# A four-mixer stack and two sandwich-normed layers on one core: in the six post norms Pool adds the scaled tile to the residual while DVE scales the next one

## The chip, the cores and the metric

The kernel runs on 1 core of one Trainium2 chip. The metric is the device time of one execution in microseconds, the median of several runs. Its engines are called by the names of the profile: PE (TensorE, matmuls), DVE (VectorE), ACT (ScalarE), POOL or Pool (GpSimd) and SP (SyncE, here the queue of the weight DMAs). Each has its own instruction stream; they are tied together by semaphores only.

## The reference, cut to what matters

A sequence of 512 tokens with 1024 features goes through four layers with pre-norms (conv, fox, gdn, swa mixers, each `x = x + mixer(rms_norm(x))`), a final norm, and then two layers of a second kind, in which what a sublayer gives is normed again ahead of the residual. The change sits in the second part:

```python
for i in range(DEPTH_2):                      # 2 layers: hgrn2 mixer, mla mixer
    a = rms_norm_2(h, pre_mix_norm[i])
    m = mixer(a)
    h = h + rms_norm_2(m, post_mix_norm[i])
    f = squared_relu_mlp(rms_norm_2(h, pre_mlp_norm[i]), w_mlp_in[i], w_mlp_out[i])
    h = h + rms_norm_2(f, post_mlp_norm[i])
    e = p[i] @ w_ple_proj[i]
    g = sigmoid(h @ w_ple_gate[i])
    h = h + rms_norm_2(g * e, ple_norm[i])
```

Three post norms in each of two layers are six: hg, mlp0, ple0, mla, mlp1, ple1.

## The kernel before, in words

Everything is held with features on the 128 partitions and the 512 tokens along the free dimension: the residual `K.X` and the sublayer's result `K.M` are eight tiles (DT = 8) of 128x512 f32 each. All matrix products are "jobs" of one 128x1024 weight tile, 391 of them, in one fixed order. A product is exact to nearly f32 by splitting both factors in a high and a low part: SP loads a weight tile into one of four slots, ACT writes its high part (`weight_high`, L337), Pool the rest (`weight_low`, L344), and PE runs three matmuls for each of the eight chunks (L388 to L390, or L939 to L941 where the tiles of the activations come one by one). Weights are prepared three jobs ahead (AHEAD = 3). Pool's program is little else than the 391 weight subtractions in order, in the GDN stage with three additional operations a head (L1296 to L1301).

Activations are split in the same way: DVE writes a tile, ACT copies it to the high part, DVE subtracts (`split_low`, L418). `opening` runs the first two jobs of a stage tile by tile, waiting for each tile's low part, so that PE can begin with the first tile.

A post norm is `post_pe`, `post_act` and `post_dve`. ACT squares the tiles of M, PE sums them over features with a matmul of ones, ACT makes `rstd` by logarithm and exponential (L457, L459). Then DVE, for each tile k, scales M by the norm's weight and rstd (L1895) and adds the result to the residual (L1899), with the scaling of tile k+1 put ahead of the addition of tile k, so that the wait for the scaled tile costs little. Each addition counts up the semaphore `x_ready`. In the two MLP posts (mlp0, mlp1) what follows is the gate product of the PLE sublayer, which reads the residual itself: ACT copies each tile of X to its high part as soon as it is added (L2298), and DVE's low part of tile k-2 is put into the same loop (`split`). In the other posts the next stage starts with a pre-norm over X: ACT squares each tile as it is added (L433), PE sums, ACT makes the next rstd, DVE scales and splits (L487, L418). In the MLP stages (behind hg and mla) DVE clears M first (eight memsets, L2234). `post_dve` ends with a wait for all eight additions. Behind the last post (ple1) DVE releases SP, which stores X.

Pool takes no part in the post norms. Its next weight subtraction hangs on ACT's high part of the weight, and that on PE's being done with the slot.

Of the kernel before, what the change touches and what calls it, by code (L numbers as in the profile page):

```python
# [18 lines left out]
ALU = mybir.AluOpType  # L19
# [6 lines left out]
DT = D // P  # L26
# [3 lines left out]
AHEAD = SLOTS - 1  # L30
CH = 64
NCH = S // CH
H8 = 8
# [87 lines left out]
FIRST_JOB = {}  # L121
# [4 lines left out]
PADDED_JOBS = N_JOBS + AHEAD  # L126
# [69 lines left out]
def at(buf, i, n=None):  # L196

    return buf[:, bass.ds(i, 1), :].rearrange("p a n -> p (a n)")


def hybrid_stack(nc, weights, x_t, p_t, consts, masks, params, positions, positions_2, sinks, out):
    const_cols = {}
    n = 0
# [7 lines left out]
    with ctx:  # L211
# [5 lines left out]
        def sem(name):  # L217
            if name not in sems:
                sems[name] = ctx.enter_context(nc.semaphore(name))
            return sems[name]  # L220

        K = Names()
# [37 lines left out]
        @block.sync  # L260
        def _(sync):
            sync.dma_start(K.const[:, :], consts).then_inc(sem("constants_in"), 16)
            sync.dma_start(K.param[:, :], params).then_inc(sem("constants_in"), 16)
            sync.dma_start(K.sinks[:, :], sinks[None, :].broadcast_to([P, 16])).then_inc(sem("constants_in"), 16)
            sync.dma_start(K.root[:, 0:2 * P], masks).then_inc(sem("masks_in"), 16)

            def fill(r, j):
                sync.wait_ge(K.job_sems["low"], j + 1)
                sync.dma_start(K.raw[:, r, :], weights[bass.ds(j, 1)].rearrange("a p n -> p (a n)")) \
                    .then_inc(K.job_sems["raw"][r], 16)  # L270

            with sync.Fori(0, PADDED_JOBS // SLOTS) as i:
                for r in range(SLOTS):
                    fill(r, i * SLOTS + r)
            for r in range(PADDED_JOBS % SLOTS):
                fill(r, PADDED_JOBS // SLOTS * SLOTS + r)
            sync.wait_ge(sem("finished"), 1)
            sync.dma_start(out.rearrange("(t p) s -> p t s", p=P), K.X[:, :, :]).then_inc(sem("stored"), 16)
            sync.wait_ge(sem("stored"), 16)

        @block.gpsimd
        def _(pool):
            pool.sem_inc(K.job_sems["low"], SLOTS)
            pool.dma_start(K.X[:, :, :], x_t.rearrange("(t p) s -> p t s", p=P)).then_inc(sem("x_in"), 16)

            e = Names()
            e.eng, e.K = pool, K
            weights_low(e, 0, FIRST_JOB["gdn"] + AHEAD + 3)
            gdn_pool(e)
            weights_low(e, FIRST_JOB["gdn"] + AHEAD + 4 * H8, PADDED_JOBS)  # L290

        @block.scalar
        def _(act):
# [46 lines left out]
def weight_low(e, c, i=None):  # L340

    K, s, off = e.K, c % SLOTS, 0 if i is None else i
    e.eng.wait_ge(K.job_sems["high"], off * SLOTS + c + 1)
    K.nc.gpsimd.tensor_tensor(K.w_lo[:, s, :], K.raw[:, s, :], K.w_hi[:, s, :].bitcast(F32),  # L344
                              ALU.subtract).then_inc(K.job_sems["low"], 1)


def weights_low(e, first, end):

    trips = (end - first) // SLOTS  # L350
    with e.eng.Fori(0, trips) as i:
        for r in range(SLOTS):
            weight_low(e, first + r, i)
    for c in range(first + trips * SLOTS, end):
        weight_low(e, c)
# [59 lines left out]
def split_low(e, stage, k, tile, src):  # L415

    e.eng.wait_ge(e.K.sem("split_high_done"), FIRST_SPLIT[stage] + k + 1)
    e.K.nc.vector.tensor_tensor(at(e.K.act_lo, tile), src, at(e.K.act_hi, tile).bitcast(F32),  # L418
                                ALU.subtract).then_inc(e.K.sem("split_done"), 1)
# [18 lines left out]
def stat_tensor(e, stage):  # L438

    K, (n, _) = e.K, STAT_SIZE[stage]  # L440
    if STAT_NO[stage]:
        e.eng.wait_ge(K.sem("rstd_ready"), STAT_NO[stage])
    if stage in SUMMED:
        e.eng.wait_ge(K.sem("square_used"), FIRST_SQUARE[stage] + n)
        K.nc.tensor.matmul(K.ps[STAT_BANK][:, :], K.c("ones")[:, 0:P], K.root[:, :], start=True, stop=True) \
            .then_inc(K.sem("sum_ready"), 1)
        return
    for k in range(n):
        t = FIRST_SQUARE[stage] + k
        e.eng.wait_ge(K.sem("square_ready"), t + 1)  # L450
        K.nc.tensor.matmul(K.ps[STAT_BANK][:, :], K.c("ones")[:, 0:P], K.sq[:, t % 2, :],  # L451
                           start=k == 0, stop=k == n - 1).then_inc(K.sem("square_used"), 1)
# [20 lines left out]
def stat_vector(e, stage):  # L473

    e.eng.wait_ge(e.K.sem("rstd_ready"), STAT_NO[stage] + 1)
# [810 lines left out]
def gdn_pool(e):  # L1286

    K, b, nc, c0 = e.K, gdn_buffers(e.K), e.K.nc, FIRST_JOB["gdn"]
    tt = nc.gpsimd.tensor_tensor

    def head(i, more):
        for r in range(4 if more else 1):
            weight_low(e, c0 + 3 + AHEAD + r, i)
        e.eng.wait_ge(K.sem("gdn_o_rstd"), i + 1)
        e.eng.wait_ge(K.sem("gdn_o_free"), i + 2)
        tt(b.o, b.o, b.r, ALU.mult).then_inc(K.sem("gdn_scaled"), 1)  # L1296
        e.eng.wait_ge(K.sem("gdn_z"), i + 1)
        e.eng.wait_ge(K.sem("gdn_scaled"), i + 1)
        tt(b.o, b.o, b.z, ALU.mult).then_inc(K.sem("y_done"), 1)
        e.eng.wait_ge(K.sem("split_high_done"), i + FIRST_SPLIT["gdn_y"] + 1)  # L1300
        tt(at(K.act_lo, i + DT), b.o, at(K.act_hi, i + DT).bitcast(F32), ALU.subtract).then_inc(K.sem("split_done"), 1)  # L1301

    with e.eng.Fori(0, H8 - 1) as i:
        head(i, True)
    head(H8 - 1, False)
# [571 lines left out]
                add_square(e, SUMMED_BY[phase], i, r)  # L1877


def post_pe(e, step):  # L1880
    stat_tensor(e, step + "_post")

# [6 lines left out]
def post_dve(e, step, weight, col0, split=None):  # L1889

    K, v = e.K, e.K.nc.vector
    stat_vector(e, step + "_post")
    for k in range(DT + 1):
        if k < DT:
            e.steps.step(v.scalar_tensor_tensor(K.M[:, k, :], K.M[:, k, :], K.col(weight, col0 + k), K.rstd[:, :],  # L1895
                                                ALU.mult, ALU.mult))
        if k:
            e.eng.wait_ge(e.steps.sem, e.steps.base + e.steps.k - (1 if k < DT else 0))
            v.tensor_tensor(K.X[:, k - 1, :], K.X[:, k - 1, :], K.M[:, k - 1, :], ALU.add).then_inc(K.sem("x_ready"), 1)  # L1899
        if split and k > 1:  # L1900
            split_low(e, split, k - 2, k - 2, K.X[:, k - 2, :])
    if split:
        split_low(e, split, DT - 1, DT - 1, K.X[:, DT - 1, :])
    e.eng.wait_ge(K.sem("x_ready"), X_DONE[step])


# [14 lines left out]
def hg_pe(e):  # L1921
# [74 lines left out]
    with e.eng.Fori(0, DT // SLOTS) as i:  # L1996
        for r in range(SLOTS):
            job(e, c0 + r, i)
    out_pe(e, "hg_out", "hg_y")
    post_pe(e, "hg")  # L2000


# [69 lines left out]
def hg_dve(e):  # L2072
# [92 lines left out]
    with e.eng.Fori(0, DT // SLOTS) as i:  # L2165
        for r in range(SLOTS):
# [4 lines left out]
            y_pair_vector(e, "hg_y", t)  # L2171
    out_m_dve(e, "hg_out", "hg")
    post_dve(e, "hg", "post_mix_norm_2", 0)


# [8 lines left out]
def mlp_pe(e, name):  # L2184
    c0 = FIRST_JOB[name]
    prenorm_pe(e, name, c0)

    def second(q):
        with e.eng.Fori(0, TRIP) as i:
            for r in range(SLOTS):  # L2190
                if r == 0:
                    job_with_waits(e, c0 + DT, q * 2 * TRIP + i, B_TILES, name + "_y", q * DT)
                else:
                    job(e, c0 + DT + r, q * 2 * TRIP + i, B_TILES)

    for r in range(2, DT):
        job(e, c0 + r)
    second(0)
    with e.eng.Fori(0, 3) as n:
        with e.eng.Fori(0, TRIP) as i:  # L2200
            for r in range(SLOTS):
                job(e, c0 + r, n * 2 * TRIP + i + 2 * TRIP)
        second(n + 1)
    post_pe(e, name)
# [25 lines left out]
def mlp_dve(e, name, layer):  # L2230
# [6 lines left out]
    with e.eng.Fori(0, 4) as q:  # L2237
# [13 lines left out]
        with e.eng.Fori(0, TRIP) as i:  # L2251
            for r in range(SLOTS):
# [7 lines left out]
                e.eng.wait_ge(K.sem("m_ready"), m_before + 1)  # L2260
                release(e, c0 + DT + r)
    post_dve(e, name, "post_mlp_norm_2", layer * DT, f"ple{layer}_h")


# [8 lines left out]
def ple_pe(e, name):  # L2273
    ring = Ring(e, "ple_aux", (4, 5, 6, 7), PLE_USES)
    c0 = FIRST_JOB[name + "_gate"]
    opening(e, c0, name + "_h")
    for r in range(2, DT):
        job(e, c0 + r)
    c0 = FIRST_JOB[name + "_proj"]
    split_wait(e, name + "_p", 2)  # L2280
    for k in range(2):
        job_start(e, c0 + k)
        for t, use in enumerate(PLE_USES):
            ring.claim(use, NTH_PLE[name] * 2 + k)
            ring.written(product(e, c0 + k, ring.bank(use)[:, :], B_TILES[:2], 2 * t))
        e.eng.wait_ge(ring.ready, (NTH_PLE[name] * 2 + k + 1) * len(PLE_USES))
        e.eng.sem_inc(e.K.job_sems["done"], 1)
    ring.wait_read("e3", NTH_PLE[name] * 2 + 1)
    post_pe(e, name)
# [473 lines left out]
```

## Time and profile before

| | us |
|---|---|
| median of 3 runs | 3296.98 (3295.8 to 3298.36) |
| the profiled execution | 3297.06 |
| its span, first to last instruction | 3295.1 |
| PE busy | 3008.9 (91%) |
| DVE busy | 1290.9 (39%) |
| ACT busy | 1261.6 (38%) |
| POOL busy | 974.3 (30%) |
| DVE, scaling in the six posts (L1895) | 35.3, 48 of 747 ns |
| DVE, addition in the six posts (L1899) | 32.5, 48 of 685 ns |
| Pool, weight subtractions (L344) | 942.1, 391 of 2411 ns |

Busy shares are averages over stages with different limits. PE's matmuls are pipelined and their ends are modelled, so two that follow each other overlap in the profile; the distance of their starts tells their pace. The duration of an instruction that waits for something other than a semaphore, a port of the memory for example, holds that wait.

### The profile page before, as it was taken

How to read it: one execution, taken by the hardware profiler on the slowest of the kernel's cores; microseconds unless marked ns; L12 is line 12 of the kernel's file. 1: busy time of each engine (PE TensorE's matmuls, PEld its weight loads, DVE VectorE, ACT ScalarE, POOL GpSimd, SP SyncE). 2: the span in 40 equal slices, each digit the busy share in tenths (PEclk: the TensorE clock that was granted, in tenths of full speed). 3: DMA queues.
4: the chain of work that ended last, by engine and by line, in shares of the span. 5: the costliest groups of instructions: out<-in, count | busy, mean ns of one | idle time of the engine just before them, and what ended most of it. 6: DMA issues, size and time to landing. Idle time of an engine off the chain costs nothing.

```text
span 3295.1 us, 42567 instructions
## 1 busy us (share of the span) xinstructions
PE 3008.9 (91%) x14200; PEld 2261.3 (69%) x14200; DVE 1290.9 (39%) x2359; ACT 1261.6 (38%) x1879; POOL 974.3 (30%) x420
## 2 busy tenths in 40 slices
PE   6999999699998898899989899998789999899997
PEld 5776776566767676677768688875544645688875
DVE  3233222576665574443342411122544243411132
ACT  4334332344442453454444422234433233422233
POOL 3443232222222223221213344432211212244432
PEclk9999999799997899898889999999899999999998
DMA  4232121111111212111102233322110201233321
GB/s 137 92 93 72 62 64 59 50 52 39 39 50 50 64 58 71 52 44 38 45 26 77 64 96 98 99 84 64 61 32 26 64 26 39 70 96 96 95 83 64
DMA packets 59504, 213.30 MB, mean 65 GB/s; under 512 B 6560, under 2 KB 6944, under 8 KB 59424
## 3 DMA queue, kind: packets, MB, share of 16 engines
q1 hardware_dynamic: 57920, 208.43, 20.3%
q0 software_dynamic: 528, 2.10, 0.2%
q10 hardware_dynamic: 976, 1.70, 0.2%
q8 instruction: 51, 0.84, 0.1%
q14 instruction: 29, 0.24, 0.0%
HBM read 210.11 MB, written 2.10 MB: 64 GB/s over the span
## 4 chain that ended last, share of the span: by engine, by line
issue 42%; PE 38%; POOL 11%; DVE 7%; ACT 1%; DMA 0%; POOLq 0%; DVEq 0%; SPq 0%; ACTq 0%; PEldq 0%
POOL weights_low L344 11%; PE bank L388 6%; PE bank L389 6%; PE bank L390 6%; PE bank L939 4%; PE bank L941 4%; PE bank L940 4%; PE bank L1036 1%; DVE work L1388 1%; DVE work L1385 1%; PE bank L737 1%; DVE work L651 1%; PE bank L451 1%; PE bank L757 1%; PE bank L736 1%
## 5 line engine op out<-in xcount | busy, mean ns | idle before, releaser
L344 POOL TENSOR_TENSOR weights_low<-weights_raw,weights_high 128x1024 fp32r<-128x1024 f32 x391 | 942.1, 2411 | 2128.1 <-ACT weights_high L337 2128.1
L388 PE MATMUL bank<-activations_high,weights_high 128*128 128x512 f32 x1880 | 743.8, 396 | 27.7 <-DVEq L2569 6.4
L389 PE MATMUL bank<-activations_low,weights_high 128*128 128x512 f32 x1880 | 735.3, 391 | 0.0
L390 PE MATMUL bank<-activations_high,weights_low 128*128 128x512 f32 x1880 | 734.8, 391 | 0.0
L337 ACT ACTIVATE weights_high<-weights_raw 128x1024 fp32r<-128x1024 f32 x391 | 411.9, 1054 | 406.9 <-PE bank L390 274.5
L939 PE MATMUL bank<-activations_high,weights_high 128*128 128x512 f32 x1200 | 521.7, 435 | 43.5 <-DVE activations_low L418 42.8
L941 PE MATMUL bank<-activations_high,weights_low 128*128 128x512 f32 x1200 | 480.9, 401 | 0.0
L940 PE MATMUL bank<-activations_low,weights_high 128*128 128x512 f32 x1200 | 480.8, 401 | 0.0
L388 PEld LDWEIGHTS bank<-activations_high,weights_high 128*128 128x128 f32 x1880 | 355.4, 189 | 113.9 <-issue 22.9
L389 PEld LDWEIGHTS bank<-activations_low,weights_high 128*128 128x128 f32 x1880 | 355.3, 189 | 76.6 <-issue 3.7
L390 PEld LDWEIGHTS bank<-activations_high,weights_low 128*128 128x128 f32 x1880 | 355.1, 189 | 75.0
L939 PEld LDWEIGHTS bank<-activations_high,weights_high 128*128 128x128 f32 x1200 | 233.9, 195 | 110.6 <-DVE activations_low L418 54.4
L941 PEld LDWEIGHTS bank<-activations_high,weights_low 128*128 128x128 f32 x1200 | 232.8, 194 | 52.4
L940 PEld LDWEIGHTS bank<-activations_low,weights_high 128*128 128x128 f32 x1200 | 234.2, 195 | 43.8 <-issue 6.5
L2259 DVE TENSOR_TENSOR mixed<-bank,mixed 128x512 f32 x64 | 44.3, 692 | 285.0 <-PE bank L390 227.9
L451 PE MATMUL bank<-squares,const 128*128 128x512 f32 x154 | 91.6, 741 | 57.9 <-ACT squares L433 49.8
L2244 DVE SCALAR_TENSOR_TENSOR to_split<-bank,work 128x512 f32<-128x512 f32 x64 | 44.3, 692 | 207.0 <-ACT work L2221 207.0
L451 PEld LDWEIGHTS bank<-squares,const 128*128 128x128 f32 x154 | 30.8, 228 | 115.0 <-issue 66.7
L2221 ACT ACTIVATE work<-bank 128x512 f32<-128x512 f32 x64 | 38.2, 597 | 154.5 <-PE bank L390 147.3
L1036 PEld LDWEIGHTS bank<-work 64*64 64x64 f32 x1344 | 52.0, 144 | 43.4 <-issue 43.4
L2590 DVE TENSOR_REDUCE work<-bank 128x1 f32<-128x512 f32 x64 | 44.3, 692 | 86.7 <-PE bank L2447 86.7
L1036 PE MATMUL bank<-work 64*64 64x64 f32 x1344 | 62.9, 235 | 15.4 <-DVE work L1458 7.6
(368 smaller groups left out, 3348.4 us busy)
## 6 DMA issues: line engine op xcount, KB each, us to landing
weights_raw<-weights SPq DMA_DIRECT2D x391, 512.0 KB, 3.5
residual<-x_t POOLq DMA_DIRECT2D x1, 2048.0 KB, 15.9
out_t<-residual SPq DMA_DIRECT2D x1, 2048.0 KB, 7.1
work<-p_t ACTq DMA_DIRECT2D x2, 512.0 KB, 3.6
const<-consts SPq DMA_DIRECT2D x1, 1001.5 KB, 4.9
work<-positions ACTq DMA_DIRECT2D x1, 256.0 KB, 3.5
root<-positions ACTq DMA_DIRECT2D x1, 256.0 KB, 3.1
param<-params SPq DMA_DIRECT2D x1, 140.5 KB, 4.9
```

Source lines behind the costliest of these rows:

```text
L337: e.K.nc.scalar.activation(e.K.w_hi[:, s, :], e.K.raw[:, s, :], ACT.Copy).then_inc(js["high"], 1)
L344: K.nc.gpsimd.tensor_tensor(K.w_lo[:, s, :], K.raw[:, s, :], K.w_hi[:, s, :].bitcast(F32), ALU.subtract).then_inc(K.job_sems["low"], 1)
L388: K.nc.tensor.matmul(dst, wh, K.act_hi[:, t, :], start=first, stop=False)
L389: K.nc.tensor.matmul(dst, wh, K.act_lo[:, t, :], start=False, stop=False)
L390: ins = K.nc.tensor.matmul(dst, wl, K.act_hi[:, t, :], start=False, stop=last)
L451: K.nc.tensor.matmul(K.ps[STAT_BANK][:, :], K.c("ones")[:, 0:P], K.sq[:, t % 2, :], start=k == 0, stop=k == n - 1).then_inc(K.sem("square_ ...
L939: K.nc.tensor.matmul(dst, wh, K.act_hi[:, t, :], start=k == 0, stop=False)
L940: K.nc.tensor.matmul(dst, wh, K.act_lo[:, t, :], start=False, stop=False)
L941: ins = K.nc.tensor.matmul(dst, wl, K.act_hi[:, t, :], start=False, stop=k == len(tiles) - 1)
L1036: ins = mm(chunk(bank(use)[h, :], c), lhs[h, c, :], rhs[h, c, :], start=True, stop=True)
L2244: v.scalar_tensor_tensor(K.y[:, 0, :], bank_of(e, c0 + r)[:, :], 0.0, relu, ALU.max, ALU.mult) \
L2259: v.tensor_tensor(m, bank_of(e, c0 + r)[:, :], m, ALU.add).then_inc(K.sem("m_ready"), 1)
```

## The change

The additions of the six posts move from DVE's program to Pool's. DVE issues its eight scalings of a post one after the other, each counting up a new semaphore `m_scaled`; Pool waits for tile k's scaling and adds it to the residual, counting up `x_ready` as DVE did. In the two MLP posts DVE's eight low parts now stand behind the eight scalings. Pool's list of weight subtractions is cut at each post: it does those of the jobs up to three ahead of the stage that follows the post, then the post's eight additions, then goes on.

```diff
--- before.py
+++ after.py
@@ -287,7 +287,12 @@
             e.eng, e.K = pool, K
             weights_low(e, 0, FIRST_JOB["gdn"] + AHEAD + 3)
             gdn_pool(e)
-            weights_low(e, FIRST_JOB["gdn"] + AHEAD + 4 * H8, PADDED_JOBS)
+            done = FIRST_JOB["gdn"] + AHEAD + 4 * H8
+            for step, following in POSTS:
+                end = FIRST_JOB[following] + AHEAD if following else PADDED_JOBS
+                weights_low(e, done, end)
+                post_pool(e, step)
+                done = end
 
         @block.scalar
         def _(act):
@@ -1877,6 +1882,17 @@
                 add_square(e, SUMMED_BY[phase], i, r)
 
 
+POSTS = [("hg", "mlp0"), ("mlp0", "ple0_gate"), ("ple0", "mla_in"), ("mla", "mlp1"), ("mlp1", "ple1_gate"), ("ple1", None)]
+
+
+def post_pool(e, step):
+
+    K, n = e.K, [name for name, _ in POSTS].index(step)
+    for k in range(DT):
+        e.eng.wait_ge(K.sem("m_scaled"), n * DT + k + 1)
+        K.nc.gpsimd.tensor_tensor(K.X[:, k, :], K.X[:, k, :], K.M[:, k, :], ALU.add).then_inc(K.sem("x_ready"), 1)
+
+
 def post_pe(e, step):
     stat_tensor(e, step + "_post")
 
@@ -1890,17 +1906,12 @@
 
     K, v = e.K, e.K.nc.vector
     stat_vector(e, step + "_post")
-    for k in range(DT + 1):
-        if k < DT:
-            e.steps.step(v.scalar_tensor_tensor(K.M[:, k, :], K.M[:, k, :], K.col(weight, col0 + k), K.rstd[:, :],
-                                                ALU.mult, ALU.mult))
-        if k:
-            e.eng.wait_ge(e.steps.sem, e.steps.base + e.steps.k - (1 if k < DT else 0))
-            v.tensor_tensor(K.X[:, k - 1, :], K.X[:, k - 1, :], K.M[:, k - 1, :], ALU.add).then_inc(K.sem("x_ready"), 1)
-        if split and k > 1:
-            split_low(e, split, k - 2, k - 2, K.X[:, k - 2, :])
+    for k in range(DT):
+        v.scalar_tensor_tensor(K.M[:, k, :], K.M[:, k, :], K.col(weight, col0 + k), K.rstd[:, :],
+                               ALU.mult, ALU.mult).then_inc(K.sem("m_scaled"), 1)
     if split:
-        split_low(e, split, DT - 1, DT - 1, K.X[:, DT - 1, :])
+        for k in range(DT):
+            split_low(e, split, k, k, K.X[:, k, :])
     e.eng.wait_ge(K.sem("x_ready"), X_DONE[step])
```

## Rows read from the trace of the kernel before

**Rows 1.** Page, part 1: busy us, share of the span, instructions, by engine.

```profile
PE 3008.9 (91%) x14200; PEld 2261.3 (69%) x14200; DVE 1290.9 (39%) x2359; ACT 1261.6 (38%) x1879; POOL 974.3 (30%) x420
```

**Rows 2.** By stretch: length, busy PE, PEld, DVE, ACT, POOL (instructions), PEclk; hg, mlp0, sum.

```profile
1837.17:1847.55 10.38, 7.55 (x12) 2.72 (x12) 10.21 (x16) 4.36 (x7) 0.00 (x0) 0.65 0.00 0
2212.85:2230.30 17.45, 13.08 (x48) 9.94 (x49) 16.32 (x26) 7.98 (x12) 0.00 (x0) 0.90 0.08 31
...
sum 76.19, PE 48.49 PEld 27.72 DVE 73.45 ACT 29.20 POOL 0.00; mean PE 8.08 PEld 4.62 DVE 12.24 ACT 4.87 POOL 0.00
```

**Rows 3.** Timeline (start us, us, engine, line, operation, tiles, count) of hg's post.

```profile
1837.17 1.42 DVE L1895 SCALAR_TENSOR_TENSOR mixed<-mixed,param,rstd 128x512 f32<-128x512 f32 x2 [3.41 <-ACT rstd L459]
...
1840.37 0.75 DVE L1895 SCALAR_TENSOR_TENSOR mixed<-mixed,param,rstd 128x512 f32<-128x512 f32 x1
...
1841.63 0.75 DVE L1895 SCALAR_TENSOR_TENSOR mixed<-mixed,param,rstd 128x512 f32<-128x512 f32 x1
...
1846.09 1.29 DVE L1899 TENSOR_TENSOR residual<-residual,mixed 128x512 f32<-128x512 f32 x2
1847.55 4.27 DVE L2234 MEMSET mixed<- 128x512 f32 x8 [0.17 <-DVE residual L1899]
1851.74 1.28 DVE L487 SCALAR_TENSOR_TENSOR to_split<-residual,param,rstd 128x512 f32<-128x512 f32 x2
```

**Rows 4.** Timeline of mlp0's post and the opening behind it.

```profile
2212.85 1.42 DVE L1895 SCALAR_TENSOR_TENSOR mixed<-mixed,param,rstd 128x512 f32<-128x512 f32 x2 [8.10 <-ACT rstd L459]
...
2216.05 0.68 DVE L418 TENSOR_TENSOR activations_low<-residual,activations_high 128x512 fp32r<-128x512 f32 x1
...
2216.79 0.79 PE L939 MATMUL bank<-activations_high,weights_high 128*128 128x512 f32 x1 [5.46 <-DVE activations_low L418]
...
2226.59 1.48 DVE L418 TENSOR_TENSOR activations_low<-residual,activations_high 128x512 fp32r<-128x512 f32 x2
...
2230.34 0.39 PE L388 MATMUL bank<-activations_high,weights_high 128*128 128x512 f32 x1
...
2230.84 2.41 POOL L344 TENSOR_TENSOR weights_low<-weights_raw,weights_high 128x1024 fp32r<-128x1024 f32 x1 [28.80 <-ACT weights_high L337]
```

**Rows 5.** Groups by line and form: DVE's additions, Pool's GDN operations (busy us, mean ns).

```profile
L1899 DVE TENSOR_TENSOR residual<-residual,mixed 128x512 f32<-128x512 f32 x48 | 32.5, 685 | 0.0
...
L1296 POOL TENSOR_TENSOR mixed<-mixed 128x512 f32<-128x512 f32 x8 | 10.3, 1293 | 146.3 <-ACT mixed L1276 146.3
L1299 POOL TENSOR_TENSOR mixed<-mixed,squares 128x512 f32<-128x512 f32 x8 | 10.2, 1278 | 1.1
```

**Rows 6.** L651's durations (ns, min/median/max); timelines around 75 and 1053 us.

```profile
L651 DVE SCALAR_TENSOR_TENSOR work<-work x8: 2766/2766/2769, 52.1 to 210.4; 128x512 f32<-128x512 f32 x8
...
74.71 2.77 DVE L651 SCALAR_TENSOR_TENSOR work<-work 128x512 f32<-128x512 f32 x1
77.51 0.75 DVE L653 SCALAR_TENSOR_TENSOR work<-work 128x512 f32<-128x512 f32 x1
...
74.31 2.62 POOL L344 TENSOR_TENSOR weights_low<-weights_raw,weights_high 128x1024 fp32r<-128x1024 f32 x1 [2.28 <-ACT weights_high L337]
...
1052.80 0.69 DVE L1547 SCALAR_TENSOR_TENSOR work<-work 128x512 f32<-128x512 f32 x1
1053.52 2.76 DVE L1548 SCALAR_TENSOR_TENSOR work<-work 128x512 f32<-128x512 f32 x1
...
1053.19 2.55 POOL L344 TENSOR_TENSOR weights_low<-weights_raw,weights_high 128x1024 fp32r<-128x1024 f32 x1 [3.43 <-ACT weights_high L337]
```

**Rows 7.** By stretch: length, busy PE, granted clock; openings of mlp0 and mlp1.

```profile
1853.79:1866.46 12.67, 12.65 (x49) 0.87 0.01 1
...
2838.37:2852.20 13.83, 13.83 (x48) 0.78 0.07 12
```

**Rows 8.** Timeline of Pool around hg's post.

```profile
1828.63 2.39 POOL L344 TENSOR_TENSOR weights_low<-weights_raw,weights_high 128x1024 fp32r<-128x1024 f32 x1 [3.05 <-ACT weights_high L337]
1863.19 2.39 POOL L344 TENSOR_TENSOR weights_low<-weights_raw,weights_high 128x1024 fp32r<-128x1024 f32 x1 [32.17 <-ACT weights_high L337]
```

## What is forecast, and from what

> **What bounds the kernel now.** Read the page's first part first [rows 1]: TensorE is busy for 91% of the span, VectorE (DVE) for 39%, Pool for 30%. On average only TensorE is short of time, so moving work from DVE to Pool is worth something only where TensorE stands still and DVE is what it waits for. The six post norms are such places. In the table by stretch [rows 2], of which hg's line, mlp0's and the sum over all six stand here, hg, ple0, mla and ple1 are alike: in hg DVE is busy 10.21 us of 10.38, Pool has nothing (x0), and TensorE does no job, only matmuls of ones against squares. In each of the two MLP posts some 17.5 us hold the post and the opening pair of gate jobs: in mlp0 DVE 16.3, TensorE 13.1. All six together are 76 us, 2.3% of the span, and that is all the change touches directly.
>
> Next, the order of work inside a post. In hg's [rows 3] DVE scales tiles 0 and 1 from 1837.17, and from then on one tile costs a scaling and an addition, 1.265 us (scalings start at 1840.37 and 1841.63). The last addition ends at 1847.38 (1846.09 + 1.29), 10.21 us after the start. The eight memsets of the next stage wait for all eight tiles and end at 1851.82, and the first pre-norm scaling stands right behind them, at 1851.74. So a shift of the last addition is passed on whole. In an MLP post [rows 4] DVE runs scaling, addition and low part of the split in turn. The first low part is there 3.88 us after the start (2216.05 + 0.68 against 2212.85), TensorE begins at 2216.79, the last low part ends at 2228.07, and the job after the opening pair starts at 2230.34, 17.49 us after the start.
>
> **The change part by part.** *Removed from DVE:* 8 additions a post, 48 of 0.685 us, 32.5 us in all [rows 5], with the waits between. *Added to Pool:* 48 additions of the same 128x512 f32 tiles. Pool has 16 such operations in the GDN stage: 1.28 to 1.29 us [rows 5]. That is the first number against the change: Pool's addition alone takes as long as DVE's scaling and addition together (1.265). Even perfectly overlapped, eight of them behind a first scaling of 0.75 us and a hand-over of 0.1 us (a guess above the few hundredths between dependent DVE instructions in [rows 6]) end at 0.75 + 0.1 + 8 x 1.28 = 11.1 us instead of 10.21. That leaves no room for a gain, and is the lower bound.
>
> *Do they overlap?* This decides the size. The scaling reads M and rstd, both in SBUF, and the nearest rows are DVE scalings of the same shape with SBUF inputs while Pool subtracts for the weights [rows 6]. In the conv stage the scaling of L651 was issued 0.40 us after a Pool subtraction had started; it took 2.77 us and ended 0.55 us after Pool (77.48 against 76.93). Its twin of L653, with Pool idle, took 0.75. All eight of L651 are like this (2766 to 2769 ns). So DVE stands still until Pool has ended, and then needs 0.55 us. The other direction: Pool's subtraction starts at 1053.19 while the scaling of L1547 runs (to 1053.49); the next scaling is issued at 1053.52, but Pool goes first, ends at 1055.74, 2.25 us after L1547, and the scaling ends 0.54 us later. Alone such a subtraction takes 2.39 [rows 8], so one that has waited saves 0.14, and one of 512 columns needs 1.28 - 0.14 = 1.14 us after the scaling before it.
>
> So they alternate. Counting from the first scaling: scaling 0 ends at 0.75, scaling 1 follows without a wait and ends at 1.42 [rows 3]; addition 0, released at 0.75, has asked meanwhile, goes next and ends at 2.56; scaling 2 ends at 3.11; and so on, 1.14 + 0.55 = 1.69 us a tile. Scaling 7 ends at 11.56, addition 6 at 12.70, addition 7, with nothing against it, at 13.98. Before it was 10.21: **+3.77 us in each of hg, ple0, mla and ple1, +15.1 us**. Behind the last addition stand the memsets (hg, mla), the statistics (ple0) and the store of the output (ple1); nothing beside it hides the shift.
>
> *The MLP posts.* The split is no longer woven in: DVE issues all eight scalings ahead of the first low part. With the alternation the last scaling ends at 11.56; addition 6, which has waited longer, goes first (12.70), and the first low part, also with two SBUF inputs, ends at 13.25 and delays addition 7 to 14.39. TensorE starts at about 13.3 instead of 3.94. From there the low parts come every 0.6 us (two in 1.29 for the additions of [rows 3]) and TensorE sets the pace. Elsewhere an opening pair takes 12.67 us from its first matmul to the next job at a mean granted clock of 0.87, and 13.83 at 0.78 [rows 7], both mixtures of the 1.2 and the 2.4 GHz level. So the end is 26.0 to 27.1 against 17.49, +8.5 to +9.65. I take 9.1, the middle: **two posts, +18.2 us**. ACT's high part of the next weight and Pool's low part of it, asked for at 17.99 now [rows 4], move with the last tile by 0.6 us and stay ahead of the opening's end.
>
> *At no cost.* Pool now waits for the scalings with weight subtractions queued behind it. The next one is asked for 17.99 us (mlp0) and 26.0 us (hg) after the start of the post [rows 4, 8], later than the last addition in every case reckoned here, and the three weights ahead were done before it (in hg 1831.02 against 1837.17) [rows 8]. So neither Pool's subtractions nor the refills that SP issues behind them are held; without that cover a late subtraction would cost at most its own 2.4 us a post.
>
> *Upper bound.* If nothing of the two overlapped, not even the 0.14 and the 0.20 us saved in those rows, a tile would cost 1.28 + 0.75 = 2.03: the last addition at 1.42 + 1.28 + 6 x 2.03 + 1.28 = 16.2 (+6.0), the first low part at 15.6 instead of 13.25 (+11.5 in all), together 4 x 6.0 + 2 x 11.5 = +47. The traced hand-overs are 0.55 and 1.14, so I keep those.
>
> A rule of the Trainium skill, "SBUF — State Buffer", section "SBUF: two separate sides", says the same as the upper bound: VectorE with two SBUF inputs and a reading GpSimd operation take one port pair as an exclusive lock, and the second "fully blocks" for the whole instruction. Against the rows it is right that one stands still, and a little too dear, since 0.55 us were left of 0.75; by its letter the sum would be +47 and the time 3344.
>
> **Sum.** 15.1 + 18.2 = +33.3 us. The profiled execution took 3297.06 us (span 3295.1, the rest around it) and the median of the runs is 3296.98; both give 3330.
>
> **The rivals.**
> *DVE keeps the port.* No row shows a stream of such DVE operations without a wait between them while Pool asks; in the rows of the collision 0.03 us lay between them, whereas the second scaling of a post starts before the first has ended (two in 1.42). If Pool cannot step in, eight scalings are done at 0.75 + 7 x 0.66 = 5.4 us and the additions end at 5.4 + 1.14 + 7 x 1.28 = 15.5, +5.3 in four posts, 21.2. In the MLP posts the first addition ends at 6.5, ACT's high part of it at 7.3, the low part then waits for addition 1 (7.8) and ends at 8.4; additions and low parts alternate at 1.69, the last low part is there at 19.4 instead of 15.2, and the next job as much later, +4.2 each, 8.4. Sum +29.6, 3327. A mixture, two scalings to an addition, would start the opening earlier and end the additions no later: 3317 to 3330.
>
> *They do overlap* (the other side). The last addition then ends at 11.1, +0.9 in four posts. In the MLP posts eight scalings end at 5.4, the first low part at 6.0, and an opening of 12.67 at 18.7, +1.2 each. Sum +6.0, 3303, within 0.2%. It decides if an addition takes 1.28 and a scaling 0.75 us while both run; then Pool's rate alone sets the end. For it speaks that the two operations touch no common data and run on different engines; against it stand all eight rows of L651.
>
> *The clock.* In the MLP posts TensorE now stands idle some 9 us longer ahead of its opening; before, it was idle 5.46 [rows 4]. If the clock comes back later for it, an opening costs at most the 1.2 us between [rows 7]'s two, in two to five openings up to 6 us on top of the alternation: 3336.
>
> **How the numbers follow.** Alternation 0.53, at 3330, its own range 3325 to 3337. DVE keeps the port, or a mixture, 0.34, 3317 to 3330. Full overlap 0.08, 3303. Whole durations or more 0.03, 3344. Something that gains, which no row bears out, 0.02. A difference of 0.2% (6.6 us) is about what a measurement of this kernel can tell. Range 3316 to 3344: every form of exclusion, from a mixture at +19 to whole durations at +47; it leaves out the overlap and the gain. Faster 0.02, same 0.08, slower 0.90.
>
> **What would show it.** In hg's post the additions come every 1.69 us and the last ends 14 us after the start, with scalings that last 1.2 us or more (alternation); or eight scalings are over at 5.4 us and the additions follow them to 15.5 (DVE keeps the port); or scalings of 0.75 run beside additions of 1.28 from 0.85 us on (overlap). In an MLP post TensorE's first matmul stands at 13.3 us, at 8.4, or at 6.0. I am wrong if hg's last addition ends before 12 us, or if the posts hold less than three quarters of the difference.

## The result, and the profile after

| | us |
|---|---|
| before, median of 6 runs | 3297.18 (3295.8 to 3298.36) |
| after, median of 6 runs | 3327.79 (3324.95 to 3328.14) |
| ratio, 95% interval | 1.0089 [1.0077, 1.0102] |
| span of the profiled execution, before and after | 3295.1 and 3323.2 |

The change costs 30.6 us. 3330 was forecast, in a range of 3316 to 3344.

The first part of the profile's page for the kernel after, to be held against [rows 1]: DVE has 48 instructions less and yet is busy 10 us more; Pool has 48 more and 80 us.

```profile
PE 3009.1 (91%) x14200; PEld 2262.7 (68%) x14200; DVE 1301.3 (39%) x2311; ACT 1261.3 (38%) x1879; POOL 1054.6 (32%) x468
```

Where these come from is seen in the groups by line and form (busy us, mean ns of one). L1910 is the scaling (L1895 before, 747 ns each), L1893 the addition that is now Pool's:

```profile
L1910 DVE SCALAR_TENSOR_TENSOR mixed<-mixed,param,rstd 128x512 f32<-128x512 f32 x48 | 68.6, 1498 | 44.3 <-ACT rstd L464 44.3
L1893 POOL TENSOR_TENSOR residual<-residual,mixed 128x512 f32<-128x512 f32 x48 | 78.6, 1671 | 74.5 <-DVE mixed L1910 74.5
```

The same 48 scalings take 68.6 us instead of 35.3, twice as long, and an addition takes 1671 ns where Pool's GDN operations of the same size take 1278 and 1293 [rows 5]. So busy time on both engines seems to hold waiting; the first experiment below bears that out.

The timeline of hg's post (start, us, engine, line, operation, tiles, count), which answers to [rows 3]; in the middle, the instructions of both engines in order of their start, scalings 0 and 1 merged, then scalings 2 to 4 and additions 0 to 3 one by one:

```profile
1836.90 11.44 DVE L1910 SCALAR_TENSOR_TENSOR mixed<-mixed,param,rstd 128x512 f32<-128x512 f32 x8 [3.44 <-ACT rstd L464]
1837.73 12.96 POOL L1893 TENSOR_TENSOR residual<-residual,mixed 128x512 f32<-128x512 f32 x8 [7.02 <-DVE mixed L1910]
...
1836.90 1.41 DVE L1910 SCALAR_TENSOR_TENSOR mixed<-mixed,param,rstd 128x512 f32<-128x512 f32 x2 [3.44 <-ACT rstd L464]
1837.73 1.70 POOL L1893 TENSOR_TENSOR residual<-residual,mixed 128x512 f32<-128x512 f32 x1 [7.02 <-DVE mixed L1910]
1838.23 1.75 DVE L1910 SCALAR_TENSOR_TENSOR mixed<-mixed,param,rstd 128x512 f32<-128x512 f32 x1
1839.39 1.71 POOL L1893 TENSOR_TENSOR residual<-residual,mixed 128x512 f32<-128x512 f32 x1
1839.91 1.75 DVE L1910 SCALAR_TENSOR_TENSOR mixed<-mixed,param,rstd 128x512 f32<-128x512 f32 x1
1841.07 1.71 POOL L1893 TENSOR_TENSOR residual<-residual,mixed 128x512 f32<-128x512 f32 x1
1841.58 1.75 DVE L1910 SCALAR_TENSOR_TENSOR mixed<-mixed,param,rstd 128x512 f32<-128x512 f32 x1
1842.74 1.71 POOL L1893 TENSOR_TENSOR residual<-residual,mixed 128x512 f32<-128x512 f32 x1
...
1850.86 4.27 DVE L2245 MEMSET mixed<- 128x512 f32 x8 [2.52 <-POOL residual L1893]
1855.05 1.28 DVE L492 SCALAR_TENSOR_TENSOR to_split<-residual,param,rstd 128x512 f32<-128x512 f32 x2
```

Read by the starts the two seem to overlap: each addition lies across the start of a scaling. Read by the ends they alternate: scaling 1 ends at 1838.31, addition 0 at 1839.43 (1.12 later), scaling 2 at 1839.98 (0.55 later), addition 1 at 1841.10 (1.12 later), scaling 3 at 1841.66, addition 2 at 1842.78. One tile costs 1.67 us where it cost 1.265. The last addition ends at 1850.69, 13.79 us after the start instead of 10.21, the memsets wait for it, and the pre-norm's first scaling stands at 18.15 us instead of 14.57.

In mlp0's post, which answers to [rows 4], the list of DVE shows the second loss. All eight low parts (L423) stand behind the eight scalings, and the first two of them last longer than the rest because they still run beside Pool's additions; TensorE's opening (L944) begins at 2229.53, 13.1 us after the start instead of 3.9, and the next job (L393) at 2242.22, 25.8 instead of 17.5:

```profile
2216.39 11.43 DVE L1910 SCALAR_TENSOR_TENSOR mixed<-mixed,param,rstd 128x512 f32<-128x512 f32 x8 [8.10 <-ACT rstd L464]
2227.74 7.04 DVE L423 TENSOR_TENSOR activations_low<-residual,activations_high 128x512 fp32r<-128x512 f32 x8
...
2217.22 13.40 POOL L1893 TENSOR_TENSOR residual<-residual,mixed 128x512 f32<-128x512 f32 x8 [11.65 <-DVE mixed L1910]
...
2229.53 0.79 PE L944 MATMUL bank<-activations_high,weights_high 128*128 128x512 f32 x1 [14.66 <-DVE activations_low L423]
...
2242.22 0.39 PE L393 MATMUL bank<-activations_high,weights_high 128*128 128x512 f32 x1
```

### The profile page after: what moved, and what is told of

The parts are those of the page before. It is cut to its first block, busy times and chain, and to the rows that moved or that the text cites. A ratio compares the mean times of both kernels' runs of the same rounds, so it can differ in the third digit from the quotient of the medians.

```text
span 3323.2 us, 42566 instructions
## 1 busy us (share of the span) xinstructions
PE 3009.1 (91%) x14200; PEld 2262.7 (68%) x14200; DVE 1301.3 (39%) x2311; ACT 1261.3 (38%) x1879; POOL 1054.6 (32%) x468
## 4 chain that ended last, share of the span: by engine, by line
PE 68%; issue 14%; DVE 12%; POOL 3%; ACT 2%; DMA 0%; DVEq 0%; SPq 0%; POOLq 0%; ACTq 0%; PEldq 0%
PE bank L393 11%; PE bank L394 11%; PE bank L395 11%; PE bank L944 7%; PE bank L946 7%; PE bank L945 7%; POOL weights_low L349 2%; PE bank L1995 1%; DVE mixed L1910 1%; PE bank L456 1%; PE bank L1041 1%; DVE work L1393 1%; PE bank L1989 1%; DVE work L1390 1%; POOL residual L1893 1%
## 5 line engine op out<-in xcount | busy, mean ns | idle before, releaser
L393 PE MATMUL bank<-activations_high,weights_high 128*128 128x512 f32 x1880 | 743.5, 395 | 28.1 <-DVEq L2580 6.5
L944 PE MATMUL bank<-activations_high,weights_high 128*128 128x512 f32 x1200 | 521.7, 435 | 61.9 <-DVE activations_low L423 61.4
L393 PEld LDWEIGHTS bank<-activations_high,weights_high 128*128 128x128 f32 x1880 | 355.2, 189 | 114.3 <-issue 23.1
L944 PEld LDWEIGHTS bank<-activations_high,weights_high 128*128 128x128 f32 x1200 | 234.6, 196 | 126.3 <-DVE activations_low L423 70.5
L456 PEld LDWEIGHTS bank<-squares,const 128*128 128x128 f32 x154 | 30.7, 229 | 123.0 <-issue 65.3
L1893 POOL TENSOR_TENSOR residual<-residual,mixed 128x512 f32<-128x512 f32 x48 | 78.6, 1671 | 74.5 <-DVE mixed L1910 74.5
L1910 DVE SCALAR_TENSOR_TENSOR mixed<-mixed,param,rstd 128x512 f32<-128x512 f32 x48 | 68.6, 1498 | 44.3 <-ACT rstd L464 44.3
```

Of the source, the lines that this page charges most:

```text
L393: K.nc.tensor.matmul(dst, wh, K.act_hi[:, t, :], start=first, stop=False)
L944: K.nc.tensor.matmul(dst, wh, K.act_hi[:, t, :], start=k == 0, stop=False)
L1893: K.nc.gpsimd.tensor_tensor(K.X[:, k, :], K.X[:, k, :], K.M[:, k, :], ALU.add).then_inc(K.sem("x_ready"), 1)
```

## The experiments

The theory: DVE's scaling and Pool's addition exclude each other because both inputs of the scaling lie in SBUF; they take turns, and the late additions and late low parts are the whole loss. The rivals: Pool is slow by itself (its own rate, its semaphores); the loss is one of the whole program (Pool's list cut into seven loops, the clock); the end of the opening is set by TensorE and not by when it starts.

**The scaling with one input in SBUF.** rstd of the posts goes into a bank of PSUM, the matmuls' result memory, that is free at that time; all else is the changed kernel. (The column with the norm's weight, one value a partition, stays in SBUF. "Input" means the 128x512 tiles here.)

```diff
+def rstd_of(K, stage):
+    return K.ps[5][:, :] if stage.endswith("_post") else K.rstd[:, :]
...
-    inverse_root(e, K.rstd[:, :], K.root[:, :], K.ps[STAT_BANK][:, :]).then_inc(K.sem("rstd_ready"), 1)
+    inverse_root(e, rstd_of(K, stage), K.root[:, :], K.ps[STAT_BANK][:, :]).then_inc(K.sem("rstd_ready"), 1)
...
-        v.scalar_tensor_tensor(K.M[:, k, :], K.M[:, k, :], K.col(weight, col0 + k), K.rstd[:, :],
+        v.scalar_tensor_tensor(K.M[:, k, :], K.M[:, k, :], K.col(weight, col0 + k), rstd_of(K, step + "_post"),
```

> The changed kernel, but in the six posts ACT writes rstd into a free PSUM bank, so that DVE's scaling has one SBUF input instead of two; Pool's additions and their order are the same. Theory (DVE and Pool exclude each other because both of the scaling's inputs lie in SBUF): scalings of about 0.7 us run on at 0.6 to 0.67 us each beside additions of 1.28, hg's last addition ends at about 11 us after the first scaling instead of 13.8, and the first matmul of an MLP post's opening stands at 6 to 7 us instead of 13.15 (the low parts still have two SBUF inputs); about 3304 us. Rival (Pool is slow by itself, by its semaphores and hand-overs, whatever DVE reads): additions still 1.67 us apart, last one at 13.8, about 3328 us.

Measured: 3302.73 (3301.09 to 3305.29), ratio to before 1.0014 [1.0004, 1.0023]. Of the 30.6 us, 4.4 are left. The timeline of its hg post, sums first, then two scalings and two additions that lie across each other, then the opening of mlp0:

```profile
1837.94 5.36 DVE L1914 SCALAR_TENSOR_TENSOR mixed<-mixed,param,bank 128x512 f32<-128x512 f32 x8 [3.18 <-ACT bank L464]
1838.76 9.87 POOL L1897 TENSOR_TENSOR residual<-residual,mixed 128x512 f32<-128x512 f32 x8 [6.74 <-DVE mixed L1914]
...
1839.26 0.74 DVE L1914 SCALAR_TENSOR_TENSOR mixed<-mixed,param,bank 128x512 f32<-128x512 f32 x1
1838.76 1.27 POOL L1897 TENSOR_TENSOR residual<-residual,mixed 128x512 f32<-128x512 f32 x1 [6.74 <-DVE mixed L1914]
1840.58 0.74 DVE L1914 SCALAR_TENSOR_TENSOR mixed<-mixed,param,bank 128x512 f32<-128x512 f32 x1
1839.99 1.27 POOL L1897 TENSOR_TENSOR residual<-residual,mixed 128x512 f32<-128x512 f32 x1
...
2219.34 9.61 DVE L423 TENSOR_TENSOR activations_low<-residual,activations_high 128x512 fp32r<-128x512 f32 x8
...
2220.45 0.80 PE L948 MATMUL bank<-activations_high,weights_high 128*128 128x512 f32 x1 [7.87 <-DVE activations_low L423]
```

The scaling is back at 0.74 us with an addition beside it, eight end in 5.36, the addition is back at 1.27, the last one ends 10.69 us after the start (1848.63), and the opening begins at 6.4 (2214.07 to 2220.45). So the exclusion is shown, and its condition too: one operand moved out of SBUF ends it. Pool by itself is not slow enough for the loss; but it is not faster than DVE either, since eight additions 1.23 us apart still end 0.5 us after DVE's own (10.69 against 10.21). The eight low parts, which still read two tiles from SBUF, take 9.61 us beside Pool's last additions, against 7.04 above, where six of them run after Pool is done: so it is not rstd alone that collides. These two remainders, some 0.5 us in each of four posts and 1.8 and 1.9 us in the two MLP posts (the next job stands at 19.27 and 19.43 us), make 5.7 us, within the interval of the 4.4 (1.3 to 7.6).

**The control.** The kernel before with rstd in PSUM in the same way, nothing on Pool (the edit above, in `post_dve` of before).

> Control: the kernel before, with rstd of the six posts in PSUM in the same way, nothing on Pool. Both theories: the same time as before within 0.1%, 3295 to 3299 us, scaling and addition together 1.2 to 1.3 us a tile. If the operand in PSUM itself made DVE faster or slower, it shows here and must be taken off the run that has it together with Pool.

Measured: 3298.18 against 3298.35 of the same chip, ratio 1.0002 [0.9992, 1.0011]. The scalings take 742 ns instead of 747:

```profile
L1899 DVE SCALAR_TENSOR_TENSOR mixed<-mixed,param,bank 128x512 f32<-128x512 f32 x48 | 35.1, 742 | 44.3 <-ACT bank L459 44.3
```

So PSUM itself is worth nothing here; what it saved above is the collision.

**No overlap of scalings and additions.** Pool waits for all eight scalings of a post. (The low parts of the MLP posts still run beside the additions.)

```diff
-        e.eng.wait_ge(K.sem("m_scaled"), n * DT + k + 1)
+        e.eng.wait_ge(K.sem("m_scaled"), n * DT + DT)
```

> The changed kernel, but Pool waits for all eight scalings of a post before its first addition: no overlap at all. Theory (the overlap is worth next to nothing, since the two exclude each other): eight scalings end at 5.4 us, the last addition of hg at 15.3 instead of 13.8, +1.5 in four posts; in the MLP posts the first low part is there at about 8.5 instead of 13.1 and the job after the opening at 21.5 instead of 25.8, -4.3 in two; about 3325 us, a little below the changed kernel. Rival (the overlap does hide the scalings, and the loss has another cause): each post longer by the 4 to 5 us of scalings no longer hidden, about 3350 us.

Measured: 3329.06 (3325.7 to 3330.5), ratio 1.0090 [1.0073, 1.0107], 30.7 us above before: the same as the changed kernel within the intervals. The timelines of hg's post and of mlp0's opening:

```profile
1841.37 5.39 DVE L1910 SCALAR_TENSOR_TENSOR mixed<-mixed,param,rstd 128x512 f32<-128x512 f32 x8 [3.36 <-ACT rstd L464]
1846.84 9.84 POOL L1893 TENSOR_TENSOR residual<-residual,mixed 128x512 f32<-128x512 f32 x8 [11.57 <-DVE mixed L1910]
...
2231.95 0.80 PE L944 MATMUL bank<-activations_high,weights_high 128*128 128x512 f32 x1 [10.13 <-DVE activations_low L423]
...
2245.68 0.39 PE L393 MATMUL bank<-activations_high,weights_high 128*128 128x512 f32 x1
```

hg's last addition ends at 15.3 us (+1.5 over the changed kernel, as expected), mlp0's opening begins at 8.6 us after its start (2223.33) and ends at 22.35 (-3.5, where -4.3 was expected). So overlapping the two, which is what the change does, is worth 1.5 us in each of the four plain posts and not the 4 to 5 us of the rival: a tile that takes turns costs 1.67 us, not much less than a scaling (0.66 from start to start) and an addition (1.23) one after the other. In the MLP posts the same overlap costs 3.5 and 4.1 us, since the low parts stand behind the scalings, and eight scalings that take turns end at 11.4 us instead of 5.4. Over the six posts the two cancel, and the time does not tell the two orders apart.

**The low parts woven in.** In the MLP posts the low part of tile k-2 stands behind scaling k, as it did before the change.

```diff
-    for k in range(DT):
-        v.scalar_tensor_tensor(K.M[:, k, :], K.M[:, k, :], K.col(weight, col0 + k), K.rstd[:, :],
-                               ALU.mult, ALU.mult).then_inc(K.sem("m_scaled"), 1)
-    if split:
-        for k in range(DT):
-            split_low(e, split, k, k, K.X[:, k, :])
+    for k in range(DT + 2):
+        if k < DT:
+            v.scalar_tensor_tensor(K.M[:, k, :], K.M[:, k, :], K.col(weight, col0 + k), K.rstd[:, :],
+                                   ALU.mult, ALU.mult).then_inc(K.sem("m_scaled"), 1)
+        if split and k > 1:
+            split_low(e, split, k - 2, k - 2, K.X[:, k - 2, :])
```

> The changed kernel, but in the two MLP posts DVE's low part of tile k-2 stands behind the scaling of tile k, as before the change, instead of all low parts behind all scalings. Theory (the late start of the opening is the order of DVE's list times the alternation): first matmul at 4.8 us instead of 13.15, a tile then costs one addition and two DVE operations, about 2.3 us, the job after the opening stands at 22.5 to 23.5 instead of 25.8: about 5 us less, 3322 us. Rival (TensorE's own pace or its clock sets the end of the opening, not when it starts): the end stays at 25 to 26 us, 3328.

Measured: 3318.35 (3317.35 to 3321.94), ratio 1.0064 [1.0047, 1.0081]: 20.0 us above before, 10.6 less than the changed kernel. TensorE's lines in mlp0 (the post starts at 2217.32) and two tiles of DVE and Pool:

```profile
2222.14 0.80 PE L944 MATMUL bank<-activations_high,weights_high 128*128 128x512 f32 x1 [6.33 <-DVE activations_low L423]
...
2238.19 0.39 PE L393 MATMUL bank<-activations_high,weights_high 128*128 128x512 f32 x1
...
2224.29 1.76 DVE L1911 SCALAR_TENSOR_TENSOR mixed<-mixed,param,rstd 128x512 f32<-128x512 f32 x1
2225.98 0.68 DVE L423 TENSOR_TENSOR activations_low<-residual,activations_high 128x512 fp32r<-128x512 f32 x1
2226.58 1.76 DVE L1911 SCALAR_TENSOR_TENSOR mixed<-mixed,param,rstd 128x512 f32<-128x512 f32 x1
...
2223.85 1.66 POOL L1893 TENSOR_TENSOR residual<-residual,mixed 128x512 f32<-128x512 f32 x1 [0.63 <-DVE mixed L1911]
2226.13 1.66 POOL L1893 TENSOR_TENSOR residual<-residual,mixed 128x512 f32<-128x512 f32 x1 [0.63 <-DVE mixed L1911]
```

The first matmul stands at 4.82 us and a tile costs 2.29, both as expected. The end of the opening, 20.87, was expected at 22.5 to 23.5: eight whole tiles were reckoned, but the last low parts have no scaling between them. Against the rival, which had the end stay at 25 to 26 us: when the opening starts does count.

**One half each.** The four posts alone, then the two MLP posts alone; the other posts keep the loop of before. The edit of the first of the two (the second has the condition the other way round):

```diff
+def ON_POOL(step):
+    return not step.startswith("mlp")
...
+    if not ON_POOL(step):
+        return post_dve_alone(e, step, weight, col0, split)
```

> The change in hg, ple0, mla and ple1 alone; both MLP posts as before. Theory (each post pays for itself): the four posts are 3.4 to 3.6 us longer each, 14 us, 3312 us; mlp0's and mlp1's openings as before (first matmul at 3.94 us, next job at 17.5). Rival (the loss comes from the whole, Pool's cut list or the clock, not from the posts): more or less than half of the changed kernel's difference by over 5 us.

Measured: 3311.44 (3310.46 to 3312.66), ratio 1.0041 [1.0026, 1.0057], +13.2 us.

> The change in the two MLP posts alone; the four others as before. Theory: first matmul of the opening at 13.15 us, next job 8.3 to 8.7 us later than before in each, some of it given back at a higher granted clock behind, 3312 to 3315 us; this run's and the other half's differences add up to the changed kernel's 30.6 within 3 us. Rival (the loss comes from the whole): they do not add up.

Measured: 3313.11 (3311.93 to 3316.7), ratio 1.0048 [1.0032, 1.0063], +14.9 us. Together 28.1 against 30.6: they add up within 3 us, though each half is uncertain by some 5 us (8.6 to 18.8 and 10.6 to 20.8). A price of Pool's cut list would be in both halves and make their sum larger than 30.6; it is, if anything, smaller. The traces say the same post by post. With the four alone hg's last addition ends at 13.79 us after the start (1837.62), as in the changed kernel, and mlp0's next job stands at 17.58 us, as before the change; with the two alone TensorE's opening in mlp0 begins at 13.16 us after the start (2214.08) and ends at 26.03, and the last additions of the four other posts end at 10.20 us. The first line is of the four alone, the others of the two alone:

```profile
1838.45 12.96 POOL L1898 TENSOR_TENSOR residual<-residual,mixed 128x512 f32<-128x512 f32 x8 [7.19 <-DVE mixed L1936]
...
2227.24 0.80 PE L945 MATMUL bank<-activations_high,weights_high 128*128 128x512 f32 x1 [14.67 <-DVE activations_low L424]
...
2240.11 0.39 PE L394 MATMUL bank<-activations_high,weights_high 128*128 128x512 f32 x1
```

So each post pays for itself.

**Sharing without the collision.** Only the last post (ple1) of the kernel before: rstd in PSUM, five additions on Pool, three on DVE, whose scaled tiles go to PSUM.

```diff
+POOL_TILES, DVE_TILES = [0, 1, 3, 4, 6], [2, 5, 7]
+SHARED_ORDER = [("s", 0), ("s", 1), ("d", 2), ("s", 3), ("s", 4), ("a", 2), ("s", 6), ("d", 5), ("d", 7), ("a", 5), ("a", 7)]
...
+        ins = v.scalar_tensor_tensor(K.M[:, k, :] if what == "s" else stage[k], K.M[:, k, :], K.col(weight, col0 + k),
+                                     rstd_of(K, step + "_post"), ALU.mult, ALU.mult)
```

> The kernel before, but in the last post (ple1), with rstd in PSUM, Pool adds five tiles and DVE three; DVE's three scaled tiles go to PSUM, so that no DVE operation of this post has two SBUF inputs. Theory (the two work side by side once no DVE operation reads twice from SBUF, and sharing by counts pays where moving all does not): DVE's 11 operations end at about 7.3 us after the first scaling, Pool's five additions at about 7, instead of 10.2; 2 to 3 us less at the end of the span, too little for the time to show (3295). Rival (Pool and DVE slow each other in another way): the post ends at 9 us or later.

Measured: 3295.88 (3293.74 to 3298.02), ratio 0.9992 [0.9983, 1.0001], which the time can't tell from no change. The profile can. By stretch, from the post's first scaling to the issue of the store: length, busy PE, PEld, DVE, ACT, POOL (instructions), granted clock:

```profile
3276.66:3284.05 7.39, 0.00 (x0) 0.00 (x0) 7.15 (x11) 0.00 (x0) 6.17 (x5) 0.55 0.00 0
```

The post takes 7.15 us on DVE and Pool's five additions 6.17 beside it, where DVE alone took 10.20. So Pool does help once no operation of DVE reads two tiles from SBUF and the work is shared instead of moved; here that is 3 us of 3297, seen in the profile of one execution. The other five posts were not tried in this way: three hang on the statistics that TensorE makes of each tile as well, and in the MLP posts the low parts would still collide, as they do in the first experiment.

## Why the prediction was right

*The bound of the posts, and no room for a gain:* right. Without any collision of the scalings eight additions end 0.5 us later than before (0.9 was reckoned: 1.28 us each, where they come 1.23 apart), and the kernel takes 3302.73 us, where 3303 was reckoned for full overlap. That these two come so near is chance in part: the plain posts lose 0.5 us instead of 0.9, the MLP openings 1.8 and 1.9 instead of 1.2. The bound holds for handing over all eight additions of a post; five of the eight, without a collision, did gain in ple1.

*The exclusion, and that the two take turns:* right, and it was read from rows of another stage. The prediction had 0.55 us left of a scaling behind Pool [rows 6] and 0.55 us it is; 1.14 us were reckoned for an addition behind a scaling, 1.12 it is; a tile 1.67 instead of 1.69. The last addition was expected at 13.98 and stands at 13.79.

*DVE keeps the port:* wrong for this kernel. No row had shown a stream without waits; the timeline shows that scaling 2 is recorded from 1838.23 on, before scaling 1 has ended (1838.31), and still goes behind the addition, which is recorded from 1837.73 on. By the time alone the two could not have been told apart: this rival was reckoned at 3327 us, and the run without overlap, which is nearly its order, took 3329.06. That the time came out near 3330 does not show the alternation; the timeline does.

*The whole durations as upper bound, +47 us:* too dear, as the rows had said; a tile took 1.67 us, not 2.03. The rule of the Trainium skill that the prediction names beside it is too dear by its letter in the same way. Another sentence of the Trainium skill, "SBUF — State Buffer", section "Who interferes with whom", bears on the first experiment: a VectorE instruction with at most one SBUF input, outside its two-port modes, does not contend with GpSimd. The trace agrees: a scaling takes 0.74 us beside an addition, against 1.75 with two inputs in SBUF.

*The terms.* In hg and mla the forecast of +3.77 became +3.58 and +3.59, in ple1 +3.55. In ple0 it is +3.36: there the last square (ACT's, for the statistics of the next pre-norm) began 0.26 us behind the last addition (2301.24) already before the change, waiting for TensorE's sum, and that part of the shift is hidden:

```profile
2301.50 0.63 ACT L433 ACTIVATE squares<-residual 128x512 f32<-128x512 f32 x1 [0.20 <-PE bank L451]
```

The four make 14.1 instead of 15.1. In the MLP posts +9.1 each became +8.35 and +8.66: the first low part came at 13.10 instead of 13.25, and the openings took 12.69 and 12.99 us, near the lower of the two values taken from [rows 7], not the middle. The two make 17.0 instead of 18.2. Sum 31.1, forecast 33.3.

*What the sum left out.* In the profiled executions the posts account for 31.1 us, and the spans differ by 28.1. Some 0.6 and 1.0 us come back between the MLP openings and the next post, and 1.1 between ple0 and mla. The stretch of the last 20 us ahead of ple0's post, before (length, busy PE, PEld, DVE, ACT, POOL, granted clock):

```profile
2270.80:2291.03 20.23, 14.83 (x37) 7.04 (x35) 4.08 (x6) 6.75 (x10) 1.51 (x1) 0.83 0.09 26
```

after, and in the control with rstd in PSUM and nothing on Pool:

```profile
2282.27:2302.30 20.03, 14.63 (x40) 7.23 (x39) 4.63 (x7) 7.24 (x11) 1.92 (x1) 0.91 0.10 28
...
2272.36:2292.59 20.23, 14.85 (x40) 7.43 (x40) 4.79 (x8) 7.46 (x11) 2.41 (x1) 0.92 0.11 34
```

The mean granted clock is higher there after the change, 0.91 of the full 2.4 GHz against 0.83, and 40 matmuls fall into the stretch instead of 37. But the control has 0.92 and 40 as well, although its posts and openings stand where they stood before. From the end of an MLP opening to the next post it takes 59.76 us in both layers; before it was 60.7 and 60.9, after 60.1 and 59.9. From ple0 to mla the run with the two MLP posts alone, which changes nothing there, is 0.8 us shorter than before. So these stretches differ by about as much between executions in which nothing was moved near them, and that the change gives the 3 us back is not shown. The medians, 30.6 apart, agree with the sum of the posts. The clock as a rival that costs up to 6 us on top did not come.

## What to carry to other kernels

Before a DVE step is moved to Pool to run beside another DVE step, count the tiles that the one that stays reads from SBUF: with two of them, and Pool reading SBUF as well, the two took turns in every post here, at 1.67 us a tile against 1.265 for both on DVE. In a trace it shows as a DVE instruction that lasts as long as the rest of Pool's and half a microsecond more, while its twin without Pool beside it is short. One operand in PSUM made the two run side by side. Even then handing over all the additions cost 4.4 us, because Pool's come only every 1.23 us and the low parts of the MLP posts still collided; sharing the tiles by the two engines' rates gained 3 us in the one post where it was tried.

## What the runs showed of the hardware that was not expected

A DVE stream does not hold the way against Pool. Although the scalings have no waits between them and the next is recorded from 0.08 us before the last has ended, Pool gets in after each (all additions but the last of hg's eight last 1.70 to 1.71 us, where they take 1.27 without a collision). In all six posts the order is that of the recorded starts: of a DVE instruction with two SBUF inputs and an addition of Pool that meet, the one that starts first in the profile ends first. And the profile books this waiting as busy time on both engines: 33.3 us on DVE's scalings (68.6 against 35.3) and about 16 on Pool's additions (78.6 against 62.8 of the run without the scalings' collision), with no waiting shown between the two. The program ties the engines together by semaphores only; here they were tied by something else as well, which no semaphore shows.
